# Where a 576-column tile of fp32r products is cut: 256 + 320 or 512 + 64

## The edit

The two matmuls of a pair take columns 0 to 511 and 512 to 575 in place of 0 to 255 and 256 to 575, in the 14 RWKV tiles and the 44 up tiles. The number of matmuls and of columns stays. VectorE's two reads of a tile keep their sizes (128 x 512 and 128 x 64); the first now reads one bank where it read two.

```diff
-            def padded_of(b):
-
-                return [(ps[:, 2 * b, 0:256], slice(0, 256)), (ps[:, 2 * b + 1, 0:320], slice(256, T))]
+            def whole_of(b):
+
+                return [(ps[:, 2 * b, 0:SEQ], slice(0, SEQ)), (ps[:, 2 * b + 1, 0:NS], slice(SEQ, T))]
...
-                project((padded_of if m_ < NR else halves_of)(m_ % 2), (wh1[m_ % 2], wl[m_ % 4]), xs1, KT, p_tile)
+                project((whole_of if m_ < NR else halves_of)(m_ % 2), (wh1[m_ % 2], wl[m_ % 4]), xs1, KT, p_tile)
...
-                project(padded_of(s), (wuh[s % 2], wl[s]), xs, KT, up_mm, act_ready=xn_split(2) if q == 0 else None)
+                project(whole_of(s), (wuh[s % 2], wl[s]), xs, KT, up_mm, act_ready=xn_split(2) if q == 0 else None)
...
-                e.tensor_tensor(u[:, 1:513].rearrange("p (h n) -> p h n", h=2), ps[:, b:b + 2, 0:256],
-                                rs[:, 0:512].rearrange("p (h n) -> p h n", h=2), ALU.mult)
+                e.tensor_tensor(u[:, 1:513], ps[:, b, :], rs[:, 0:SEQ], ALU.mult)
                 e.tensor_tensor(u[:, 513:585].rearrange("p (b n) -> p b n", b=DB)[:, :, 1:9],
-                                ps[:, b + 1, 256:320].rearrange("p (b n) -> p b n", b=DB),
+                                ps[:, b + 1, 0:NS].rearrange("p (b n) -> p b n", b=DB),
                                 rs[:, 512:576].rearrange("p (b n) -> p b n", b=DB), ALU.mult).then_inc(u_ready, 1)
...
-                e.tensor_tensor(cu[s][:, 2:514].rearrange("p (h n) -> p h n", h=2), ps[:, 2 * s:2 * s + 2, 0:256],
-                                rs[:, 0:512].rearrange("p (h n) -> p h n", h=2), ALU.mult)
+                e.tensor_tensor(cu[s][:, 2:514], ps[:, 2 * s, :], rs[:, 0:SEQ], ALU.mult)
                 e.tensor_tensor(cu[s][:, 514:594].rearrange("p (b n) -> p b n", b=DB)[:, :, 2:10],
-                                ps[:, 2 * s + 1, 256:320].rearrange("p (b n) -> p b n", b=DB),
+                                ps[:, 2 * s + 1, 0:NS].rearrange("p (b n) -> p b n", b=DB),
                                 rs[:, 512:576].rearrange("p (b n) -> p b n", b=DB), ALU.mult).then_inc(up_ev, 1)
```

## The program it belongs to

```python
SEQ, DEC_BATCH, DEC_SEQ = 512, 8, 8
D_MODEL, D_FF = 1024, 2816
RWKV_PROJ = 1792
...
xn = rmsnorm(x, ln1_g)
qa, ka, va, pb, gates = jnp.split(xn @ w_in, SPLIT_IN, axis=-1)
...
u = rmsnorm(h, ln2_g) @ w_up
uc = jnp.concatenate([conv_prev.astype(u.dtype), u], axis=1)
cv = conv_b
for i in range(CONV_W):
    cv = cv + uc[:, i:i + T] * conv_w[i]
val, gt = jnp.split(cv, 2, axis=-1)
out = h + (jax.nn.silu(gt) * val) @ w_down
```

## Where the time went without the edit

| | |
|---|---|
| time, median of 3 runs | 1408.37 us (1399.96 to 1413.76) |
| the profiled execution's own time | 1406.64 us |
| its span in the trace | 1404.8 us |
| TensorE busy | 1266.9 us (90%) |
| TensorE weight loads busy | 1135.7 us (81%) |
| VectorE busy | 632.6 us (45%) |
| ScalarE busy | 417.2 us (30%) |
| GpSimd busy | 443.9 us (32%) |
| mean granted TensorE clock | 0.955 of full speed |

### Profiler output for the unedited kernel

How to read it: one execution, slowest core, us unless ns; L and a number is a source line. 1 busy time by engine, 2 the same in 40 slices (tenths; PEclk the granted TensorE clock), 3 DMA queues, 4 the chain that set the end, 5 groups by cost and what they waited for, 6 DMA issues and landing times. The chain is left out here.

```text
span 1404.8 us, 33420 instructions
## 1 busy us (share of the span) xinstructions
PE 1266.9 (90%) x14362; PEld 1135.7 (81%) x14362; DVE 632.6 (45%) x1124; ACT 417.2 (30%) x828; POOL 443.9 (32%) x305
## 2 busy tenths in 40 slices
PE   4999997886998988888677999998999999999995
PEld 3998995664666666666447999998999999999995
DVE  6366895343365545434446222323545444450003
ACT  5041321212332332222343222233333333341110
POOL 5243452001011101111002333463565555565430
PEclk8999998989899999999888999999999999999998
DMA  5222216657787877967851222231222222222221
GB/s 196 76 95 74 76 48 242 242 215 262 278 336 272 312 284 276 326 243 265 325 189 43 78 87 79 99 110 44 84 82 83 84 80 86 96 83 83 83 74 68
DMA packets 57253, 216.30 MB, mean 154 GB/s; under 512 B 6609, under 2 KB 6994, under 8 KB 56338
## 3 DMA queue, kind: packets, MB, share of 16 engines
q1 hardware_dynamic: 57106, 214.17, 42.6%
HBM read 207.78 MB, written 6.37 MB: 152 GB/s over the span
## 5 line engine op out<-in xcount | busy, mean ns | idle before, releaser
L582 PE MATMUL ps<-buffer_at 128*128 128x288 f32 (+2 forms) x5760 | 778.4, 298 | 12.5 <-DVE buffer_at L1827 7.5
L582 PEld LDWEIGHTS ps<-buffer_at 128*128 128x128 f32 x5760 | 774.2, 190 | 17.9 <-issue 12.0
L1368 POOL TENSOR_TENSOR buffer_at<-buffer_at 128x1024 fp32r<-128x1024 f32 (+1 forms) x118 | 331.9, 2815 | 364.0 <-ACT buffer_at L1097 363.4
L1097 ACT ACTIVATE buffer_at<-buffer_at 128x1024 fp32r<-128x1024 f32 (+1 forms) x118 | 129.2, 1097 | 296.7 <-PE ps L582 136.3
L1424 POOL TENSOR_TENSOR buffer_at<-buffer_at 128x256 f32<-128x256 f32 x45 | 40.0, 921 | 390.9 <-DVE buffer_at L1658 390.9
L894 PE MATMUL ps<-buffer_at 128*32 128x256 f32 x1024 | 75.2, 412 | 21.2 <-DMA buffer_at<-in_kvcache 20.3
L2021 DVE TENSOR_TENSOR buffer_at<-ps,buffer_at 128x512 f32<-128x512 f32 x44 | 30.5, 693 | 126.0 <-PE ps L582 125.9
L1339 ACT ACTIVATE buffer_at<-buffer_at 128x592 f32<-128x592 f32 x44 | 39.0, 887 | 162.2 <-DVE buffer_at L2023 158.9
L925 PE MATMUL ps<-buffer_at 128*32 128x128 f32 x2048 | 74.6, 290 | 7.6 <-ACT buffer_at L1213 7.5
L1757 DVE TENSOR_REDUCE buffer_at<-ps 128x1 f32<-128x256 f32 (+1 forms) x68 | 28.1, 413 | 99.1 <-PE ps L894 97.9
L925 PEld LDWEIGHTS ps<-buffer_at 128*32 128x32 f32 x2048 | 56.1, 116 | 16.7 <-ACT buffer_at L1213 8.9
(11 more groups left out here) (222 smaller groups left out, 1428.5 us busy)
## 6 DMA issues: line engine op xcount, KB each, us to landing
buffer_at<-in_kvcache SPq DMA_DIRECT2D x256, 512.0 KB, 4.9
buffer_at<-in_w_up SPq DMA_DIRECT2D x44, 512.0 KB, 3.5
buffer_at<-in_w_in SPq DMA_DIRECT2D x42, 512.0 KB, 3.5
buffer_at<-in_w_down SPq DMA_DIRECT2D x16, 704.0 KB, 4.0
buffer_at<-in_w_br SPq DMA_DIRECT2D x8, 512.0 KB, 3.4
buffer_at<-in_w_o SPq DMA_DIRECT2D x8, 512.0 KB, 3.4
buffer_at<-in_xin SPq DMA_DIRECT2D x4, 576.0 KB, 6.8
buffer_at<-in_xin SPq DMA_DIRECT2D x1, 2304.0 KB, 11.8
```

What stands on the lines that cost most here:

```text
L582: ins = e.matmul(out, lhs, rhs[:, cols], start=(start and i == 0), stop=(stop and i == 2))
L1097: e.activation(hi[:, :, :], raw, ACT.Copy).then_inc(w_hi, 1)
L1368: e.tensor_tensor(lo[:, :, :], raw, hi[:, :, :], ALU.subtract).then_inc(w_lo, 1)
```

## Timing with the edit

The kernel now needs 6.9% more time.

The changed kernel takes 1506.53 us (median of 4 runs, 1490.63 to 1507.79) against 1405.21 us for the kernel before (median of 4): a ratio of 1.0686, 95% interval 1.0608 to 1.0765. It is about 101 us slower.

The account below looks back on a forecast made before the run. TensorE was taken to bound the RWKV and up tiles. 80 to 92 ns more for each of 1392 pairs gave 111 to 128 us, taken as 114, on top of 1408 us: 1522 us, range 1404 to 1545.

Parts of the forecast that it names:

- TensorE bounds both stretches: RWKV and up tiles: TensorE busy 107.81 of 110 and 280.27 of 285 us, so pair changes reach the end nearly whole.
- The eviction's new shape: VectorE's reads in the up tiles: sizes stay, work for only 136.39 of 285 us, so slack absorbs the new shape.
- A pair will take 350 ns: RWKV and up tiles: each of 1392 pairs goes from 270 to 350 ns, adding 111 us; 114 us taken.
- The narrow matmul costs 122 ns: 64-column matmul of each pair: may fall back to plain fp32's rate, 1.90 ns a column, so 122 ns instead of 42.
- Two reasons: 64-column matmul: little time to load the next weights under it, and a possible fall to plain fp32's rate; 122 ns.
- Columns cost about 0.42 ns: Matmuls of a pair: 0.42 ns a column plus some 15 ns each, so 512 columns cost 228 ns and 64 cost 42.
- On the other side: 64-column matmul keeps the wide rate, weights load in time; pair stays 270 ns, time 1408 us; within 1% given 0.17.
- a partly hidden load: 64-column matmul: a weight load partly hidden would put the time between 1408 and 1522 us; no separate chance given.

## Afterwards

### Why the prediction was right in its number and half right in its reason

The main cause: with 512 + 64 columns, every second matmul streams only 64 columns, which takes about 30 ns, and the load of the next 128x128 fp32r weights, about 107 ns, does not fit under it. TensorE waits until the weights are there, 1392 times: the time from one load's start to the next was 108 ns at a 64-column matmul, where the price of its columns would have been about 30. With the change a tile (24 pairs of matmuls) took 8.21 us in place of 6.40 us, and the kernel 1506.5 in place of 1405.2 us. When the loads that pass during the 64-column matmuls were halved in 15 of 24 pairs, the tile fell to 7.41 us and the kernel to 1465.6 us; when as many of the loads that pass during the 512-column matmuls were halved instead, the tile stayed at 8.25 us and the kernel at 1508.8 us.

- *TensorE bounds both stretches, so a change in a pair reaches the end nearly whole.* Right. A pair became 75.5 ns longer; over 1392 pairs that is 105 us, and the medians differ by 101 us. The other engines had the same work and waited longer.
- *The eviction's new shape costs nothing.* Right: VectorE's read of a tile took 0.69 us from two banks and takes 0.69 us from one.
- *A pair will take 350 ns, 80 ns more, 111 us in all (114 taken).* Nearly right: 342.2 ns, 75.5 ns more.
- *The narrow matmul costs 122 ns, because its columns may run at plain fp32's 1.90 ns each.* This is the step that failed, though its size came out near. Two reasons were named, the load of the next weights and a fall in rate, and the price was taken from the second. The runs showed the first. With the pair cut into 448 + 128 columns, the narrow matmul would have cost 243 ns at that rate; the tile took 7.52 us, and the narrow matmul 108 ns, the same as for 64 columns, and the same again with 384 + 192 (6.83 us a tile). That 64 columns at 1.90 ns are 122 ns and a weight load is 107 ns is a coincidence of this width.
- *Columns cost about 0.42 ns, with 15 ns beside them per matmul.* Mis-sized, and not to be had from its rows: a pair at 270 ns and two 288-column matmuls at 132 ns each are both 576 columns in two matmuls, so they can't tell a price a column from a fixed part. Matmuls of 256 to 512 columns show 0.45 ns a column and 2 to 3 ns a matmul. It did no harm to the sum: 512 columns were priced at 228 ns and took 233.
- *On the other side, the pair stays at 270 ns if the weights come in time; a partly hidden load lands between.* The second half of this was the mechanism: a load of about 107 ns with some 30 ns of streaming to hide under. The weights came in time before because both matmuls of a pair were long enough: 256 columns took 118 ns, just over the floor of 108 to 109 ns. The room under the 512-column matmul is of no use to the short one: during its 233 ns one load went by, and the next began only with the short matmul.

The trace of before already held a sign of it: the records of this line's weight loads filled 774.2 us, nearly all of its matmuls' time, with 17.9 us idle. That is not their price, since a load's record lasts 190 ns and records overlap; but loads started 118 ns apart at the 256-column matmuls, so a load took 118 ns at most if loads pass one at a time, and a bound for the narrow matmul could have been read. After the change the loads sat idle for 74.2 us, in the long matmuls, while TensorE waited for them at the short ones.

The Trainium skill has the price that was missing: its page "TensorE: Matmul & The Clock Gate", section "LDWEIGHTS (loading the stationary operand)", puts a weight load at P / 1.2 ns for P weight columns, which is 107 ns for 128, and the runs here agree (53 ns came back for 64 weight columns left out). An estimate by that figure, with the 228 ns that the prediction gave 512 columns, is 228 + 107 = 335 ns for a pair; 342.2 ns were measured.

### What to carry to other kernels

Where each matmul loads its own weights, price it as the longer of its stream and the load of the next weights: here max(0.45 ns x columns + 2 to 3 ns, 109 ns) for fp32r with 128 weight columns. By this estimate a matmul of fewer than about 240 columns pays for columns that it does not have; no run cut between 192, which did, and 256, which did not. Cut a tile so that each piece is long enough to cover a load, as 256 + 320 and 288 + 288 are here; total columns and instruction counts say nothing about it. Where records overlap, the distances between the starts of weight loads give each matmul's share, which their mean durations hide. To tell a floor from a rate, move the cut and see whether the short piece's price follows its width; to tell what the floor is, shorten the suspected load alone, and then the same load in a place where it should be free.

### What the runs showed of the hardware that was not expected

- A narrow fp32r matmul has no higher price per column: matmuls of 64, 128 and 192 columns all cost 108 ns from load to load.
- At a granted clock of 1.00 a streamed fp32r column cost 0.45 ns (118 ns for 256 columns, 233 ns for 512), not the 0.417 ns of one period at 2.4 GHz. Why is open.
- Room under a 512-column matmul (233 ns against a load of 107 ns) was not used for the load after the next: two loads would have fitted into it, yet only one started in each such slot, and the second always passed during the short matmul. No run tried to bring a load two matmuls ahead.
